# A hybrid decoder layer on eight cores: where the first tile of x comes from, the order of a row in the last attention, and the centring of the last tile's norms

### What does this kernel compute?

```python
def layer_norm(x, g, b):
    mu = jnp.mean(x, axis=-1, keepdims=True)
    var = jnp.mean(jnp.square(x - mu), axis=-1, keepdims=True)
    return (x - mu) * lax.rsqrt(var + LN_EPS) * g + b

def swiglu(x, w_up, w_down):
    gate, up = jnp.split(x @ w_up, 2, axis=-1)
    return (jax.nn.silu(gate) * up) @ w_down

def hybrid_mixer(x, ...):
    q, k, v, h, g_b, g_c, gates = jnp.split(x @ w_in, SPLITS, axis=-1)
    y_attn = moba_attention(q, k, v) @ w_proj_attn   # block-sparse: own block of 256 keys and 3 chosen past ones
    y_conv = (g_b * short_conv(g_c * h, conv_w, conv_b)) @ w_proj_conv
    gate_attn, gate_conv = jnp.split(jax.nn.sigmoid(gates + b_gate), 2, axis=-1)
    return (gate_attn * y_attn + gate_conv * y_conv) @ w_out

# ALPHA = 2 ** 0.25; x is (8, 2048, 1024) f32, D_FF = 2816, 8 heads of 128
x = layer_norm(ALPHA * x + 0.5 * swiglu(x, ffn1_w_up, ffn1_w_down), ln1_g, ln1_b)
x = layer_norm(ALPHA * x + hybrid_mixer(x, ...), ln2_g, ln2_b)
x = layer_norm(ALPHA * x + 0.5 * swiglu(x, ffn2_w_up, ffn2_w_down), ln3_g, ln3_b)
```

### What does the change do?

Four things change. (1) The first tile of x is fetched once, as f32 in eight parts by SyncE's queue into xf, and ScalarE (even chunks) and VectorE (odd chunks) cast it into xb[0]; the later fetch of 2 MB is gone. The first weight panel is fetched in two halves, and GpSimd waits for the front half before it issues the rest. (2) In the rows of the last attention the transposes of the row before (T, TD) come ahead of the product and of EX, the product turned back comes behind the second half of the transposes, and VectorE (and for some units ScalarE too) does its part of the units A only behind the exponentials. (3) The tile of ones holds 1/1024, so that the sums come out as means, and the square of the mean is made by ScalarE. The second and third norm of tile 3 take the mean off the chunks (centre), four of them ahead of the scale, and then only multiply; in the third, GpSimd takes it off chunks 4 to 7. Their last two square sums are added earlier. (4) The held down units' residuals come behind the norm on VectorE and ScalarE; the table of Ln is loaded ahead of time (PL) at two places; the norms of tiles 0 to 2 are spread wider in two places, and the third norm of tile 2 moves further into the feed-forward of tile 3.

```diff
+def bare(t, li):
+    return t == 3 and li > 0
 def rows_of(t):
...
     out = mixed(convs[:12], ups(t - 1, 2)) + downs(t - 1, 2)
-    return out + with_norm(mixed(convs[12:], ups(t + 1, 1)), t - 1, 2, 2, 2) + downs(t + 1, 1)
+    return out + with_norm(mixed(convs[12:], ups(t + 1, 1)), t - 1, 2, 2, 4) + downs(t + 1, 1)
...
         out += [("S",) + row + (0,), ("S",) + row + (1,), ("RM",) + row + (0,), ("RM",) + row + (1,)]
+        if t == 3:
+            out += A + (turned(p, 0) if p else []) + (product(pp) if pp else []) + [("EX",) + row + (0,), ("EX",) + row + (1,)]
+            out += [("E" if kept_back(u) else "EV",) + u for u in A] + B + (turned(p, 1) if p else []) + (back(pp) if pp else []) + C
+            pp, p = p, row
+            continue
         out += A + (product(pp) if pp else []) + [("EX",) + row + (0,), ("EX",) + row + (1,)]
...
     return out + fill, last
+def kept_back(u):
+    return u[0] == "D" or (u[0] == "C" and u[3] == 1)
...
         out += tail + gp
+        if t == 3:
+            out += [("PL",)]
         out += [("W", t, n) for n in range(8)]
-    out += with_norm([("D", 2, 2, n, part) for n in range(8 - HELD, 8) for part in range(2)], 3, 1, 2, 0)
-    out += with_norm([x for x in stage_ffn(3, 2)], 2, 2, 4, 2)
+    held = [("D", 2, 2, n, part) for n in range(8 - HELD, 8) for part in range(2)]
+    out += with_norm(held, 3, 1, 2, 0, False) + [("E",) + u for u in held]
+    units = stage_ffn(3, 2)
+    last = []
+    for i, x in enumerate(units):
+        last += [x] + ([("LF", 3, 1, (i - 3) // 2)] if 3 <= i < 19 and i % 2 else []) + ([("PL",)] if i == 2 * NJ - 1 else [])
+    out += with_norm(last, 2, 2, 32, 2)
     out += [("LM", 3, 2), ("LR", 3, 2)] + [(k, 3, 2, c) for c in range(8) for k in ("LX", "LF")]
...
 PLAN = plan()
+TAKEN = {x[1:] for x in PLAN if x[0] == "E"}
+TAKEN_V = {x[1:] for x in PLAN if x[0] in ("E", "EV")}
...
+        mean3 = late[:, 2 * T:3 * T]
...
                 gi = PANEL_NO[panel_key(unit, i)]
-                if here["panel"] != gi:
+                if gi == 0 and unit == ("U", 0, 1, 0, 0):
+                    if i == 0:
+                        e.wait_ge(*at("slot0", 0, "front"))
+                elif here["panel"] != gi:
                     e.wait_ge(*at("slot%d" % (gi % NSLOT), gi))
...
                         def first(k):
-                            if k % 2 == 0:
-                                e.wait_ge(*at("xbq%d" % (k // 2)))
+                            e.wait_ge(*at("xca" if k % 2 == 0 else "xcd", k))
                     elif w == 1:
...
                 for m, a in enumerate((a1, a2)):
-                    b, before = any_bank(("LM", t, li, m), ("lnd", t, li, "mean" if m == 0 else "var"))
+                    b, before = any_bank(("LM", t, li, m), ("mean",) if (t, li, m) == (3, 2, 0) else (("xc", t, li, 7) if bare(t, li) else ("lnd", t, li, "nmr")) if m == 0 else ("lnd", t, li, "var"))
                     open_bank(before)
...
             def norm_scale(t, li):
-                _, a2 = accs(t, li)
+                a1, a2 = accs(t, li)
+                e.wait_ge(*at("mm", "LM", t, li, 0))
+                e.activation(out=a1, in_=pbk[bank_of["LM", t, li, 0]][:, :], func=AF.Square).then_inc(*sig("msq", t, li))
                 e.wait_ge(*at("lnd", t, li, "var"))
...
+            for c in range(0, 8, 2):
+                e.wait_ge(*at("xq%d" % c))
+                e.copy(out=xb[0][:, c, :], in_=xf[:, c * T:(c + 1) * T]).then_inc(*sig("xca", c))
             e.wait_ge(*at("vecl"))
...
             for x in PLAN:
+                if x in TAKEN:
+                    continue
+                if x[0] == "E":
+                    x = x[1:]
                 kind = x[0]
...
                     square("W", x[1], 0, x[2])
+                elif kind == "PL":
+                    e.activation(out=epst[:, 1:2], in_=epst[:, 0:1], func=AF.Ln).then_inc(*sig("lntab"))
                 elif kind == "LM":
...
                     e.wait_ge(*at("mm", *key))
-                    e.wait_ge(*(at("xfl", t) if w == 1 else at("xfn", t, 1, n)))
+                    e.wait_ge(*((at("xfl", t) if t > 0 else at("xq%d" % n)) if w == 1 else at("xfn", t, 1, n)))
                 e.scalar_tensor_tensor(out=x, in0=pbk[bank_of[key]][:, :], scalar=coef, in1=old, op0=ALU.mult,
...
                 split = (kind, t, w) == ("D", 2, 2) and HELD
-                if n > 0 and not (split and n == 8 - HELD):
+                if n > 0 and not (split and n == 8 - HELD) and not (bare(t, li) and n == 7):
                     add_square(t, li, n - 1)
-                if n == 7 or (split and n == 7 - HELD):
+                if n == 7 or (split and n == 7 - HELD) or (bare(t, li) and n == 6):
                     add_square(t, li, n)
+            def centre(t, li, c):
+                x = xfc(t, li, c)
+                e.tensor_tensor(out=x, in0=x, in1=mean3 if li == 2 else pbk[bank_of["LM", t, li, 0]][:, :], op=ALU.subtract).then_inc(*sig("xc", t, li, c))
...
                 a1, a2 = accs(t, li)
-                e.wait_ge(*at("mm", "LM", t, li, 0))
-                e.tensor_scalar(out=a1, in0=pbk[bank_of["LM", t, li, 0]][:, :], scalar1=1.0 / D, scalar2=None,
-                                op0=ALU.mult).then_inc(*sig("lnd", t, li, "mean"))
-                e.wait_ge(*at("lnd", t, li, "mean"))
+                e.wait_ge(*at("msq", t, li))
+                if bare(t, li):
+                    e.wait_ge(*at("mm", "LM", t, li, 0))
+                    if li == 2:
+                        e.tensor_copy(out=mean3, in_=pbk[bank_of["LM", t, li, 0]][:, :]).then_inc(*sig("mean"))
+                        e.wait_ge(*at("mean"))
+                    centre(t, li, 0)
+                    centre(t, li, 1)
                 e.wait_ge(*at("mm", "LM", t, li, 1))
-                e.tensor_tensor(out=a2, in0=a1, in1=a1, op=ALU.mult).then_inc(*sig("lnd", t, li, "msq"))
-                e.wait_ge(*at("lnd", t, li, "msq"))
-                e.scalar_tensor_tensor(out=a2, in0=pbk[bank_of["LM", t, li, 1]][:, :], scalar=1.0 / D, in1=a2,
-                                       op0=ALU.mult, op1=ALU.subtract).then_inc(*sig("lnd", t, li, "var"))
+                e.tensor_tensor(out=a2, in0=pbk[bank_of["LM", t, li, 1]][:, :], in1=a1,
+                                op=ALU.subtract).then_inc(*sig("lnd", t, li, "var"))
+                if bare(t, li):
+                    centre(t, li, 2)
+                    centre(t, li, 3)
             def norm_shift(t, li):
+                if bare(t, li):
+                    return
                 a1, a2 = accs(t, li)
                 e.wait_ge(*at("rstd", t, li, 1))
-                e.scalar_tensor_tensor(out=a1, in0=a1, scalar=-1.0, in1=a2, op0=ALU.mult,
+                e.scalar_tensor_tensor(out=a1, in0=pbk[bank_of["LM", t, li, 0]][:, :], scalar=-1.0, in1=a2, op0=ALU.mult,
                                        op1=ALU.mult).then_inc(*sig("lnd", t, li, "nmr"))
...
                 x = xfc(t, li, c)
+                if bare(t, li):
+                    if c > 3 and li == 1:
+                        centre(t, li, c)
+                    if c > 3 and li == 2:
+                        e.wait_ge(*at("xcp", t, li, c))
+                    else:
+                        e.wait_ge(*at("xc", t, li, c))
+                    if c == 0:
+                        e.wait_ge(*at("rstd", t, li, 1))
+                    e.tensor_tensor(out=x, in0=x, in1=a2, op=ALU.mult).then_inc(*sig("xhat", t, li, c, 1))
+                    return
                 if c == 0:
...
+            for c in range(1, 8, 2):
+                e.wait_ge(*at("xq%d" % c))
+                e.tensor_copy(out=xb[0][:, c, :], in_=xf[:, c * T:(c + 1) * T]).then_inc(*sig("xcd", c))
             e.wait_ge(*at("vecl"))
...
             for x in PLAN:
+                if x in TAKEN_V:
+                    continue
+                if x[0] in ("E", "EV"):
+                    x = x[1:]
                 kind = x[0]
...
-            for q in range(4):
-                if q == 0:
-                    feed(0)
-                e.dma_start(out=xb[0][:, 2 * q:2 * q + 2, :], in_=xTv[:, 2 * q:2 * q + 2, 0:T]).then_inc(*landed("xbq%d" % q))
-            e.memset(onesf[:], 1.0).then_inc(*sig("setup", "ones"))
+            first = wpk[0:128 * 2048].rearrange("(p f) -> p f", p=128)
+            e.dma_start(out=ring[0][:, 0:1024], in_=first[:, 0:1024]).then_inc(*landed("slot0", 0, "front"))
+            e.wait_ge(*at("slot0", 0, "front"))
+            e.dma_start(out=ring[0][:, 1024:2048], in_=first[:, 1024:2048]).then_inc(*landed("slot0", 0))
+            e.memset(onesf[:], 1.0 / D).then_inc(*sig("setup", "ones"))
             e.memset(epst[:], EPS_S).then_inc(*sig("setup", "eps"))
...
+            e.wait_ge(*at("mean"))
+            for c in range(4, 8):
+                x = xfc(3, 2, c)
+                e.tensor_tensor(out=x, in0=x, in1=mean3, op=ALU.subtract).then_inc(*sig("xcp", 3, 2, c))
         @block.sync
...
+            for c in range(8):
```

(9 more changed lines are left out.)

### What did one profiled run look like?

How to read it: one execution, slowest core, us unless ns; L and a number is a source line. 1 busy time by engine, 2 the same in 40 slices (tenths; PEclk the granted TensorE clock), 3 DMA queues, 4 the chain that set the end, 5 groups by cost and what they waited for, 6 DMA issues and landing times.

```text
span 1862.5 us, 30857 instructions; the slowest of 8 cores (1858.1 to 1862.5 us)
## 1 busy us (share of the span) xinstructions
PE 1766.0 (95%) x9712; PEld 877.4 (47%) x9712; DVE 1075.4 (58%) x2007; ACT 721.0 (39%) x1553; POOL 240.8 (13%) x459
## 2 busy tenths in 40 slices
PE   6899999999999999999999989999989899898995
PEld 2344544445544444444655534544455555543442
DVE  1125456557555675556766667655767676537425
ACT  1114333344422332253544354434455555514312
POOL 2111111111111111111111101111100000011110
PEclk9999999999999999999999999999999999999997
DMA  9999999999999899999889979999965555798892
GB/s 149 182 168 158 189 174 140 155 200 161 141 137 152 145 179 170 148 201 164 129 128 138 147 121 170 140 153 186 160 103 81 80 86 86 129 148 142 150 169 66
DMA packets 86427, 271.12 MB, mean 146 GB/s; under 512 B 9344, under 2 KB 13440, under 8 KB 86272
## 3 DMA queue, kind: packets, MB, share of 16 engines
q0 software_dynamic: 68000, 235.50, 83.0%
q1 hardware_dynamic: 18272, 33.64, 5.9%
HBM read 487.80 MB, written 16.78 MB: 271 GB/s over the span
## 4 chain that ended last, share of the span: by engine, by line
PE 79%; DVE 10%; issue 5%; ACT 4%; DMA 2%; DVEq 0%; POOL 0%; ACTq 0%; POOLq 0%
PE scr L542 35%; PE pb L542 33%; PE pb L674 3%; PE scr L622 2%; DMA ring<-wpk 2%; PE pb L701 2%; PE scr L656 1%; ACT P L846 1%; PE pb L622 1%; DVE bm L1069 1%; DVE bm L1075 1%; PE pb L696 1%; PE scr L658 1%; DMA xb<-xT 1%; PE scr L595 1%
## 5 line engine op out<-in xcount | busy, mean ns | idle before, releaser
L542 PE MATMUL pb<-xb,ring 128*128 128x512 bf16 x2480 | 580.4, 382 | 5.6 <-DVE tb L936 3.2
L542 PE MATMUL scr<-xb,ring 128*128 128x512 bf16 x2192 | 508.6, 383 | 31.8 <-DMA xb<-xT 14.2
L1199 POOL DMA_DIRECT2D ring<-wpk x441 | 233.6, 531 | 1570.2 <-PE scr L542 621.3
L542 PEld LDWEIGHTS pb<-xb,ring 128*128 128x128 bf16 x2480 | 236.9, 98 | 272.3 <-issue 16.8
L542 PEld LDWEIGHTS scr<-xb,ring 128*128 128x128 bf16 x2192 | 212.4, 99 | 288.5 <-issue 52.2
L542 PE MATMUL pb<-hF,ring 128*128 128x512 bf16 x804 | 181.4, 379 | 0.0
L542 PE MATMUL scr<-hF,ring 128*128 128x512 bf16 x796 | 179.1, 379 | 1.3 <-DVE hF L1149 1.3
L801 ACT ACTIVATE tb<-xf 128x512 f32<-128x512 f32 x80 | 50.4, 631 | 231.7 <-DVE xf L974 197.7
L542 PEld LDWEIGHTS scr<-hF,ring 128*128 128x128 bf16 x796 | 76.7, 98 | 89.7 <-issue 3.2
L542 PEld LDWEIGHTS pb<-hF,ring 128*128 128x128 bf16 x804 | 77.0, 98 | 86.6
L945 DVE TENSOR_TENSOR hF<-tb,scr 128x512 bf16<-128x512 f32 x76 | 52.1, 686 | 107.2 <-PE scr L542 99.1
(11 more groups left out here) (141 smaller groups left out, 1871.4 us busy)
## 6 DMA issues: line engine op xcount, KB each, us to landing
ring<-wpk POOLq DMA_DIRECT2D x441, 512.0 KB, 10.2
xf<-xT SPq DMA_DIRECT2D x4, 2048.0 KB, 30.7
spill<-xf SPq DMA_DIRECT2D x32, 256.0 KB, 14.6
hF<-spill SPq DMA_DIRECT2D x24, 256.0 KB, 13.8
outT<-xf SPq DMA_DIRECT2D x24, 256.0 KB, 10.4
xb<-xT POOLq DMA_DIRECT2D x3, 1024.0 KB, 14.9
KT<-spill SPq DMA_DIRECT2D x8, 256.0 KB, 6.3
outT<-KT SPq DMA_DIRECT2D x8, 256.0 KB, 2.9
```

What stands on the lines that cost most here:

```text
L542: ins = e.matmul(pbk[b][:, :], lhsT=w[:, c0:c0 + 128], rhs=rhs(i), start=(opens and i == 0), stop=(closes and i == last), skip_group_check ...
L1199: e.dma_start(out=ring[slot][:], in_=src).then_inc(*landed("slot%d" % slot, gi))
```

### What were the times without the change?

| | |
|---|---|
| time, median of 3 runs | 1866.1 us (lowest 1864.11) |
| the profiled execution: its time, its span | 1864.06 us, 1862.5 us |
| busy: PE, VectorE (DVE), ScalarE (ACT), GpSimd (POOL) | 1766.0 (95%), 1075.4 (58%), 721.0 (39%), 240.8 us (13%) |
| granted clock, mean of the cores | 0.985 to 0.986 |
| DMA queue q0, GpSimd's, with cast | 235.50 MB written, 83.0% of 16 engines' span |
| DMA queue q1, SyncE's, without cast | 33.64 MB, 5.9% of 16 engines' span |
| xf<-xT, SyncE's queue | 4 times 2048.0 KB, 30.7 us from issue to landing |
| PE's longest waits in 1200 to 1640 us | L707 on the quotient ob 6.9 us, L674 on PT from VectorE 6.8, L696 on PT from ScalarE 5.4, L656 on ScalarE's exponentials 3.5 |
| PE's waits in 0 to 80 us | x (DMA xb<-xT) 14.2 us, weights (DMA ring<-wpk) 8.6 and 0.3 us |

### What was predicted before the run?

TensorE was taken to bound the kernel; gains of 7, 8, 6 and 7.5 us were summed as 28, with 26 kept, giving 1840 us, range 1828 to 1854 in 8 of 10 cases.

### Did it help?

Change in run time: -1.4%.

The changed kernel takes 1839.7 us (median; lowest 1838.04) against 1866.1 us: a ratio of 0.9859 with a 95% interval of 0.9837 to 0.9881, so 26 us or 1.4% less. In both profiled executions core 6 is the slowest; its span went from 1862.5 to 1836.4 us. In some executions the cores of one die had a lower granted clock and took longer: one such is among the four behind the 1839.7 us (the other three took 1838.0, 1838.3 and 1841.1 us), and of the experiments only the times of the others are given.

The account below looks back on a forecast made before the run.

Parts of the forecast that it names:

- The four gains: Four places where TensorE stands idle: start 7 us, last attention 8, second norm of tile 3 6, end 7.5.
- the last attention: Last attention, TensorE idle 27 of 280 us: the new row order removes a third, 8 us.
- the end: Behind the last matmuls, 25.3 us: the add of 0.70 us falls out of each of eight chunks; gain 7.5 us.
- the second norm: Second norm of tile 3, TensorE idle 5 us, clock 0.90 behind: norm ends before the held matmuls; gain 6 us.
- the start: Kernel start: first matmul some 4 us earlier, late weight panel about 7 us earlier; gain 7 us, not 11.
- the sum of 28: Whole kernel: the four gains total 28 us, of which 26 were kept because the attention's part was least sure.
- The other step: At the start, DMA engines are full: dropping x's second fetch, 2.1 MB or 6.9 us, brings the late panel about 7 us earlier.
- The reasoning on the order of a row: Last attention: a product between the transposes' halves and other work moved from in front of the softmax save 8 us.
- ScalarE's closing operation: At the end, ScalarE at 0.81 us a chunk sets the pace: 6.5 us instead of 12.
- GpSimd's help: At the end, the 7.5 us gain holds if GpSimd takes its four chunks off in time.
- the 0.6 that the forecast estimated: In the end's chain, a table load within the 1.28 us, put at 0.6 us by estimate.

### Why was the prediction right, and where its steps were not?

The forecast of 1840 us (1828 to 1854) met the measured 1839.7 us. The four gains that it named are all there, but that the number is so close is in part luck: the last attention and the end were put 5.2 and 3.4 us too high, the second norm and the start 2.5 and 0.7 us too low, 2.3 us came where nothing was forecast, and 2 us had been taken off the sum of 28.

- **Main cause.** The kernel is bounded by TensorE, and the change removes places where TensorE stands idle or runs at half clock behind idleness. The two largest stretches are the start, 7.7 us shorter (148.5 to 140.8 us from the beginning to the sums of the first norm), and the second norm of the last tile with the feed-forward behind it, 8.5 us shorter (143.6 to 135.1 us). Together they are 16 of the 26 us.
- **The start: 7 us predicted, 7.7 found, but by one way and not by two.** The forecast took it that TensorE's first matmul waited for x until 17.3 us and would start some 4 us earlier. Both failed: before, it had started at 12.03 us (only the last two chunks of x kept TensorE until 17.26 us), and after, it started at 13.53 us on the same core and at 10.8 to 14.3 us over the eight. Half of the first weight panel now shares the DMA engines with 2 MB of x and takes 10.14 us, and the rest of the weights, and the tile of ones that the first matmul waits for, come behind it. The other step held: the DMA engines are full (share 1.0 in the first 80 us), and 2 MB less bring the late panel at 73.2 instead of 79.6 us. With only the second fetch of x added to the changed kernel, the waits for weights went from 4.2 to 10.2 us, the sums of the first norm from 140.8 back to 147.5 us, and the kernel took 1843.1 us.
- **The last attention: 8 us predicted, 2.8 found.** The reasoning on the order of a row held: with the old row order in the changed kernel, TensorE waits 7.5 us for the quotient and 11.6 us for the transposed probabilities, the stretch is 7.1 us longer, and the kernel took 1843.4 to 1845.7 us. Part of what is saved comes back as new waits, 3.5 us for ScalarE's copy of a finished row and 2.5 us for an input (co) from VectorE. The step that failed is that the clock stood at nothing in this term: over the stretch TensorE was at half clock for 13.7 us before on most cores and for 17.1 us after. Among cores with the same 17.1 us at half clock the stretch went from 443 to 437.7 us, 5.3 us less. With the old row order in the changed kernel it took 4.3 us longer than in the kernel before: some 2.5 us of these are the clock (20.5 us at half), and 1.8 us stay open.
- **The second norm of tile 3: 6 us predicted, 8.5 found.** TensorE had waited 5.1 us for the normed chunks, and ran at a mean clock of 0.75 in the 12 us around it (half clock for 6.8 us, which costs 3.4 us); both are gone, and 5.1 and 3.4 make the 8.5. The forecast gave the clock too little. It did not see either that two parts of the change do the same work twice, the centring (the mean taken off four chunks ahead of the scale) and the residuals of the four held down units put behind the norm: with the centring undone the kernel took 1839.7 us, with the held residuals put back in the midst of the norm 1838.2 us, with both undone 1844.0 us. One makes enough room, and the second adds nothing that can be told from the spread of the changed kernel (1838.0 to 1841.1 us). They account for 5.4 of the 8.5 us; the rest may come from what was never undone (the table of Ln loaded ahead, the square of the mean on ScalarE, the output rows moved), and was not taken apart.
- **The end: 7.5 us predicted, 4.1 found (25.3 to 21.15 us).** That ScalarE's closing operation would become the pace of the eight chunks held: they took 5.75 us instead of 10.6. The step that failed is that GpSimd's help had only one condition, that its four chunks come in time. They did; but VectorE's operations with both inputs in SBUF took up to 1.75 us instead of 0.69 beside GpSimd's of 1.70, a cost that the forecast put at nothing. The extra time is 1.1 us in the first two centrings, 1.5 in the next two and 1.1 in the first multiplication, and 0.4 of it would have been idle time. So ScalarE's closing operations begin 12.1 us behind the last down matmul, where it was 11.7 us before; without GpSimd they begin 8.9 us behind it. These 3.1 us are most of the missing 3.4. Without GpSimd, VectorE does four operations more, all at 0.69 us, and the kernel took 1837.4 us with an end of 19.66 us: by this stretch the help costs 1.5 us. The operation that reads one input from PSUM stayed at 0.68 us beside GpSimd. The Trainium skill, "SBUF — State Buffer", section "SBUF: two separate sides", states this as a port pair that a VectorE instruction with two SBUF inputs and a GpSimd instruction that reads SBUF hold in turn, each for a whole instruction; by that rule the operation with one PSUM input is free, and the trace agrees on both, with 1.75 and 0.68 us.
- **Not foreseen:** 2.3 us between the sums of the first norm and those of tile 2's mixer norm (1105.6 to 1103.3 us on the median core). Nearly all of it lies between the sums of the fourth and of the fifth of the twelve norms, which were 163.0 us apart and are 160.4; no run took it apart.
- **ScalarE's table load.** The last norm before had a load in its chain ahead of Ln (1.28 us, from 1843.68 us, right behind VectorE's variance); after it there is none, and Ln starts 0.1 us behind the variance. The Trainium skill, "ScalarE: Activation LUTs", section "What ACT_TABLE_LOAD costs", states about 1283 ns for the load, and the trace of before has the same figure. Loading ahead therefore saves 1.28 us, not the 0.6 that the forecast estimated.

### What carries over to other kernels?

Where the DMA engines are full, count bytes up to the moment at which the weights come late; when the first matmul starts is another question, and here it hardly moved (10.8 to 14.3 us over the cores, 11.6 to 13.9 us before). When two changes remove one wait, try each alone, since one may be enough. Before giving GpSimd a part of VectorE's elementwise work in SBUF, see whether both then run at the same time: beside it VectorE's operation took up to 1.75 us, as long as GpSimd's, and not 0.69. When a stretch differs by a few us between kernels, compare cores with the same time at half clock.

### What was not expected of the hardware?

- A VectorE tensor_tensor of 128x512 f32 with both inputs in SBUF took 0.69 us alone and up to 1.75 us beside a GpSimd one of 1.70 us; with one input in PSUM it took 0.68 us beside it.
- The granted clock fell to half (1.2 GHz of 2.4) for 3.4 us behind waits of TensorE of 3.1 us in all (three for xb, in the run with both parts of norm 2 undone).
- In the stretch of the changed kernel that holds the last attention, one core was at half clock for 6.8 us in all and took 433.0 us, and another of the same execution was at half clock for 17.1 us and took 437.7 us, with the same work.
